# One 8 KB home for both halves of the heads' weighted sums, and a full late slot in the room that it leaves

## The diff under test

Both halves of the heads' sums get one home `zT` of 8 KB (PART columns a step in place of 512). The second half overwrites the first, which only works for steps that are copied after `values(0)` has read the first half. So the first two steps of the second half go to `gr`, which is dead by then, and `values(0)` is moved by one step: PE now runs it between steps 1 and 2. The 8 KB that this frees lie beside `zTg`, and the slot `late_values` takes both: 16 KB, a full block. Its first block is now `f0g0`, and with that the first block of `late_tokens` becomes `f1g0`; `fd5` loses its special place and is loaded last, in its turn.

```diff
-LATE = {"gla": LOAD["dv1"], "bias": LOAD["ub0"], "rows": LOAD["ub1"], "tokens": LOAD["f0u1"],
-        "values": LOAD["fd5"]}
+LATE = {"gla": LOAD["dv1"], "bias": LOAD["ub0"], "rows": LOAD["ub1"], "tokens": LOAD["f1g0"],
+        "values": LOAD["f0g0"]}
...
-        zT = put("zT", [P, KT, AH * OWN])
-        G0 = put.here()
+        zT = put("zT", [P, KT, PART])
+        Z1 = put.here()
+        G0 = region(Z1 + 4 * KT * PART).here()
+        put = region(G0, B0)
         zTg = put("zTg", [P, KT, GH * OWN])
...
+        def zT_of(half, m):
+
+            return gr[:, m * PART:(m + 1) * PART] if half and m < 2 else zT[:, m, :]
...
-                              ("values", G0, R2)):
+                              ("values", Z1, R2)):
...
-            for name in LOADS[EARLY:-1]:
-                if LOAD[name] == LATE["tokens"]:
-                    own(LOADS[-1])
+            for name in LOADS[EARLY:]:
                 own(name)
...
                     act.wait_ge(s["zt_mm"], (half + 1) * KT + m + 1)
-                    act.activation(pair_heads(zT[:, m, :], half), pb[:, m % 2, 0:PART].rearrange("p (a n) -> p a n", a=2),
-                                   ACT.Copy).then_inc(s["zt_ok"], 1)
+                    if (half, m) == (1, 0):
+                        act.wait_ge(s["ya_ok"], 2)
+                    act.activation(zT_of(half, m), pb[:, m % 2, 0:PART], ACT.Copy).then_inc(s["zt_ok"], 1)
...
-                            h = 4 * g + 2 * c + j
+                            h = 2 * g + j
...
-                                           zT[:, k, h * OWN:(h + 1) * OWN], ring_at(name)[:, o:o + DH],
+                                           zT_of(c, k)[:, h * OWN:(h + 1) * OWN], ring_at(name)[:, o:o + DH],
...
-                    if (half, m) == (1, 0):
+                    if (half, m) == (1, 1):
                         values(0)
```

## What the kernel has to compute

```python
h = h + 0.5 * swiglu(rmsnorm(h, norm_ffn1[l]), ffn1_w_gate[l], ffn1_w_up[l], ffn1_w_down[l])
u = rmsnorm(h, norm_mix[l])
(gq, gk, gv, gr, glr, dq, dk_, dv_, iq, ik, iw, ga, gb) = split_in(u @ w_in[l])
y_a = gla_mixer(gq, gk, gv, gr, glr, gla_w_lr[l], gla_b_lr[l], gla_norm[l])
y_b = dsa_mixer(dq, dk_, dv_, iq, ik, iw, rel_bias)
merged = jax.nn.sigmoid(ga) * (y_a @ w_up_a[l]) + jax.nn.sigmoid(gb) * (y_b @ w_up_b[l])
h = h + merged @ w_out[l]
h = h + 0.5 * swiglu(rmsnorm(h, norm_ffn2[l]), ffn2_w_gate[l], ffn2_w_up[l], ffn2_w_down[l])
```

## Baseline

| what | us |
|---|---|
| median of 3 runs (slowest core) | 717.0 (716.8 to 717.34) |
| time of the profiled execution | 717.7 |
| its span on the slowest core, core 2 | 715.9 |
| spans of the eight cores | 705.0 to 715.9 |
| busy: PE / DVE / ACT / POOL | 687.1 / 283.5 / 207.5 / 201.2 |
| read from memory by a core | 122.42 MB |

### Profiler output for the unedited kernel

The page is one execution under the profiler, slowest core; times in us unless marked ns, Lnnn a source line. Parts: engine busy times, 40 slices in busy tenths (PEclk is TensorE's granted clock), DMA queues, the critical chain, the costliest instruction groups (busy, mean ns, idle before and its releaser), DMA issues. The chain is left out here.

```text
span 715.9 us, 11384 instructions; the slowest of 8 cores (705.0 to 715.9 us)
## 1 busy us (share of the span) xinstructions
PE 687.1 (96%) x5027; PEld 585.2 (82%) x5027; DVE 283.5 (40%) x345; ACT 207.5 (29%) x322; POOL 201.2 (28%) x140
## 2 busy tenths in 40 slices
PE   6799999999999999999999989989999999999976
PEld 6799999899999999999999988824666767753343
DVE  4773353354235433542354866393433000021101
ACT  5332322222222222222222633116644231111010
POOL 3333533542454245434542542010090000000000
PEclk7799999999999999999999999999999999999988
DMA  8135944843552144214321423465991999799992
GB/s 257 53 108 130 224 121 99 268 136 103 160 176 76 45 108 142 60 45 131 120 60 45 133 86 106 164 209 203 317 336 33 321 301 322 265 320 320 336 345 111
DMA packets 24505, 123.44 MB, mean 172 GB/s; under 512 B 2864, under 2 KB 5680, under 8 KB 19976
## 3 DMA queue, kind: packets, MB, share of 16 engines
q1 hardware_dynamic: 23344, 121.14, 52.9%
q10 hardware_dynamic: 1112, 1.57, 0.7%
HBM read 122.42 MB, written 0.28 MB: 171 GB/s over the span
## 5 line engine op out<-in xcount | busy, mean ns | idle before, releaser
L416 POOL TENSOR_TENSOR wl<-raw,wh 128x1024 fp32r<-128x1024 f32 (+2 forms) x96 | 175.4, 1830 | 261.3 <-ACT wh L474 261.3
L752 PE MATMUL pb<-xh,wh 128*128 128x264 f32 x784 | 164.0, 291 | 9.0 <-DVE xl L1200 6.8
L752 PE MATMUL pb<-xl,wh 128*128 128x264 f32 x784 | 162.2, 289 | 0.0
L752 PE MATMUL pb<-xh,wl 128*128 128x264 f32 x784 | 161.7, 288 | 0.0
L474 ACT ACTIVATE wh<-raw 128x1024 fp32r<-128x1024 f32 (+2 forms) x97 | 80.6, 831 | 257.4 <-PE pb L752 233.4
L752 PEld LDWEIGHTS pb<-xh,wh 128*128 128x128 f32 x784 | 124.5, 192 | 11.9 <-issue 5.9
L752 PEld LDWEIGHTS pb<-xl,wh 128*128 128x128 f32 x784 | 124.0, 192 | 0.0
L752 PEld LDWEIGHTS pb<-xh,wl 128*128 128x128 f32 x784 | 123.6, 192 | 0.0
L752 PE MATMUL pb<-ah,wh 128*128 128x264 f32 x352 | 71.9, 285 | 0.0
L752 PE MATMUL pb<-ah,wl 128*128 128x264 f32 x352 | 71.6, 285 | 0.0
L752 PE MATMUL pb<-al,wh 128*128 128x264 f32 x352 | 71.6, 285 | 0.0
(11 more groups left out here) (253 smaller groups left out, 623.9 us busy)
## 6 DMA issues: line engine op xcount, KB each, us to landing
ring<-in_w_own SPq DMA_DIRECT2D x19, 2048.0 KB, 13.5
raw<-in_w_up SPq DMA_DIRECT2D x44, 512.0 KB, 4.0
ring<-in_w_own SPq DMA_DIRECT2D x20, 512.0 KB, 5.5
raw<-in_w_down SPq DMA_DIRECT2D x32, 256.0 KB, 2.7
late_gla<-in_w_own SPq DMA_DIRECT2D x3, 2048.0 KB, 16.1
late_bias<-in_w_own SPq DMA_DIRECT2D x3, 2048.0 KB, 18.6
late_rows<-in_w_own SPq DMA_DIRECT2D x3, 2048.0 KB, 18.0
ring<-in_w_own SPq DMA_DIRECT2D x4, 1536.0 KB, 22.8
```

What stands on the lines that cost most here:

```text
L416: pool.tensor_tensor(wl[:, g % SPLIT, 0:cols], raw[:, g % RAW, 0:cols], f(wh[:, g % SPLIT, 0:cols]), ALU.subtract).then_inc(s["w_lo"], 1)
L752: mm = pe.matmul(pb[:, b + i, 0:HALF], w, x[:, k, i * HALF:(i + 1) * HALF], start=k == 0 and n == 0, stop=k == kts - 1 and n == 2)
```

## On the chip

Run time went down by 0.85%.

The changed kernel takes 711.28 us (median of 4 runs, 710.47 to 711.73) against 717.17 us (4 runs, 716.8 to 717.88): the ratio is 0.9915, with a 95% interval of 0.9898 to 0.9931. That is 6.1 us less, 4.9 to 7.3. The forecast was 712.0, 5.0 less, in a range of 709.0 to 714.8. All times here are from runs in the fast of the chip's two states, in which the cores of both dies take about the same time. The profiled execution took 711.46 us with a span of 709.7 on core 1, which is the slowest now; the spans of the eight cores run from 702.5 to 709.7.

A forecast was written before the change was run, and what follows sets the result against it. The prediction took block landings from 680 us on, plus PE's work after the last, as the bound. A gain of 5.3 us less 0.3 for contention, 5.0, gave 712.0 us from 717.0, range 709.0 to 714.8.

The forecast's parts named there:

- What bounds the end: From 680 us, block landings set the end, plus PE's work after the last: `fd4` (4.43 us) and `fd5` (2.28).
- The queue before 617.81: Before the weighted sums end, one MB more fits the DMA idle time (604 to 621 us), margin 1 to 2 us.
- The queue after 617.81: After the weighted sums, each block lands one place earlier: `fd3` at 693.80, `fd4` at 699.19, `fd5` at 701.6.
- PE at the end: The down product ends at 704.7 (full clock) or 705.9 (lower clock) against 710.59: 5.9 or 4.7 us less.
- The split: Of the gain at the end, about 3 us is earlier drain, the rest 1 MB instead of 2 MB being last.
- Contention: Filling the DMA pause takes something from the neighbour core: 0.3 us taken, upper bound 1.2, 0.5 by the skill's figures.
- The slowest core: For the whole span, core 2 stays slowest at 710.0 to 711.2, with core 6 at 709.1.
- The move of `values(0)`: In the second half's first steps, 64 matmuls move behind one step of 1.85 us; cost: nothing.
- PE without any wait: Rival at the down product: blocks land earlier, product ends at 700.4, time 706.8; a larger gain (706.8 to 710.5) had 10 in 100.

The follow-up runs named there:

- f0u1_late: Changed kernel, but SP also waits for the end of the weighted sums before issuing `f0u1`; ratio 1.0004 to the kernel before.
- half_block_first: Changed kernel with half block `fd5` loaded ahead of `fd0` and used right behind it, so full block `fd4` lands last; ratio 0.9924 to the kernel before.
- zt_home_only: Changed kernel's `zT` home, two steps in `gr` and moved `values(0)`, but with the old slots and old queue; ratio 0.9993 to the kernel before.

## Afterwards

### Why the prediction was right

*What bounds the end.* Right. The waits for `fd0` to `fd2` are gone and those for `fd3` and `fd4` came out at 2.51 and 1.21 us, forecast at 2.5 and 1.8. f0u1_late shows that it is the queue: with the pause emptied again the whole gain is lost.

*The queue before 617.81.* Right: the extra MB fits into the pause. The share of 604 to 617 rose from 0.76 to 0.99, and 1.3 MB more are moved up to 621 on core 1. The queue was to last until 618.3 and ran dry at about 618.1. The margin was about the 1 to 2 us: from 617 to 621 the share of 0.61 leaves 1.6 us idle.

*The queue after 617.81.* Right: each block in the place of the one before it. `fd3` and `fd4` landed at 694.17 and 699.06, forecast 693.80 and 699.19.

*PE at the end.* The forecast had two ends, 704.7 with the full clock and 705.9 with the lower one, and took the middle. The full clock came, on the slowest core all the way (3.67 us for each block), and the product ended at 704.46. For this case 5.9 us stood there, against the measured 6.1. Some of that is the clock and not the queue. On core 2 before:

```profile
699.20:703.60 4.40, 4.40 (x32) 2.52 (x32) 0.00 (x0) 0.00 (x0) 0.00 (x0) 0.81 0.63 268
```

At a granted clock of 0.81 `fd4` and `fd5` took 6.5 us behind the last landing there (704.06 to 710.59), and take 5.4 on core 1 now. So about 1.1 us of the difference between these two cores is the clock; the mean down product of the eight cores got 4.9 us shorter. The profiles speak for a link between the pause and the clock: in the five kernels with 1 MB or nothing in it, 11 of 40 cores run their last matmuls at this slower pace (2.28 us for the 16 of `fd5`, or 4.43 for the 32 of `fd4` where it is used last), all of them among cores 0 to 3, and in the five profiles with the pause filled none of 40 does. But that the clock stays up because the waits are fewer was not tested, and it isn't a rule from these traces: core 1 of the kernel before ran all its blocks at 3.67 us too, with 8.9 us of waits.

*The split.* I had put about 3 us down to the earlier drain and the rest to the smaller last block. The amounts hold within their scatter, 3.1 and 2.4 by the experiments. The second name doesn't quite: half_block_first has a full block last and keeps nearly everything. What counts is that PE no longer holds back a half block that it could have used, and not which block is the last.

*Contention.* A term that the time can't decide: I had taken 0.3 us off, and 5.9 without it is as near to 6.1 as 4.9 to 7.3 can tell. The rates point to a price. From 604 to 621, over the eight cores, the transfers moved 270 GB/s at a share of 0.72 before, which is 375 GB/s for each unit of busy time, and 317 GB/s at 0.91 in the changed kernel, which is 347. In all the profiles this figure is 366 to 380 where the pause holds 1 MB or nothing, and 347 to 360 where it is filled. Of the 1.05 MB added, 317 x 17 - 270 x 17 = 0.80 MB were moved by 621; the missing 0.25 MB are 0.8 us at 317 GB/s, an estimate from above, as a part can come from cores that get there later. So the step was right in kind, and its 0.3 us may be too little. That it is the neighbour is not shown, since no trace has only one of two neighbours busy. By the Trainium skill (HBM Reference, Specifications) two cores that stream at once get about 358 GB/s each; 347 to 360 is near that, and the estimate by its figures, 0.5 us, is below what the run times can tell.

*The slowest core.* This step failed: core 2 was to stay the slowest, and core 1 is. In both profiles the slowest is the core that starts the down product latest, at 681.25 before and 680.31 now, and which core is the slowest changes from execution to execution.

*The move of `values(0)`.* Right, nothing: zt_home_only is at 0.9993.

*A rival that was priced wrong.* PE without any wait was said to need `fd4` 2.4 us before 699.19. By the forecast's own starts PE would come to `fd3` at 691.3, 2.5 us before it lands, and to `fd4` at 694.9, 4.3 us before: that rival was farther off than it said.

### What to carry to other kernels

Where a transfer queue is full up to the end, look for the last time that it was empty: a byte that is moved ahead of that pause is worth about its whole transfer time (some 3 us per MB here). A gain ahead of the pause should then be worth nothing, which no run here tested. Then see what is left to compute when the last byte lands: use what has landed long ago during the waits, and wait for the last blocks in smaller pieces. The change with the last blocks in halves (halved_fd345) took 8.1 us off. The early use brought 2.4 us on the kernel before, and the halves 1.9 us on the changed one; neither needs more room in SBUF, but the two were not run together without the filled pause.

### What the runs showed of the hardware

DMAs of 1 MB at the end of the queue moved at the rate of those of 2 MB: on core 4 of halved_fd345 the halves landed 2.47 and 2.50 us apart (694.73, 697.20, 699.70), and a full block in the changed kernel took 4.89 (694.17 to 699.06). And a wait of some 2 us for a load sometimes leaves PE with slow matmuls behind it and sometimes not: on core 2 of the kernel before, a wait of 1.77 us stands ahead of 5.74 us for a block, and on core 1 of the changed one a wait of 2.51 ahead of 3.67. What decides that is open. The slow block of core 2 ran partly at 1.2 GHz:

```profile
688.50:691.50 3.00, 3.00 (x16) 1.66 (x14) 0.00 (x0) 0.00 (x0) 0.00 (x0) 0.50 0.99 339
```

So this core shows two lower paces in one stretch: a granted clock of 0.50 for some 3 us, and one of 0.81 that holds through the blocks behind it, where it takes 4.43 us for a block.
